# A decoder layer on eight cores: LayerNorm statistics taken beside the writes of the residual, and Newton steps on VectorE in place of Sqrt on ScalarE

## The chip, the cores and the metric

The kernel runs as one program on all 8 cores of a Trainium2 chip. Core b computes one prompt of 2048 positions and 16 of the 128 sample rows; the cores share nothing and don't talk to each other. The metric is the device time of the slowest core, in microseconds (us).

## The reference, cut to what matters

One layer of a decoder, D = 1024, for each of 2048 + 16 rows per core:

```
z = x @ w_in + b_in                  -> u_a (512) | z_b (1024) | gate_a (1024) | gate_b (1024)
y_a = S5 scan of u_a, then GELU;     y_a = y_a * sigmoid(y_a @ w_glu + b_glu)
u_b, v_b = split(gelu(z_b));         v_b = LN(v_b)            # 512 wide
y_b = u_b * (tril(W_s) v_b + b)      # within 128 rows, 4 heads
m   = sigmoid(gate_a) * (y_a @ W_pa) + sigmoid(gate_b) * (y_b @ W_pb)
x1  = LN1(alpha * x + m @ W_o + b_o)                          # 1024 wide
x2  = LN2(alpha * x1 + relu(x1 @ W_up + b_up)^2 @ W_down + b_down
          + sigmoid(x1 @ W_pg + b_pg) * (p @ W_ple))          # 1024 wide
LN(x) = (x - mean) * rsqrt(var + 1e-5) * g + b
```

There are thus three LayerNorms per row: the one of v, LN1 and LN2. Outputs are x2, the final S5 states and the normalised v of the sample rows.

## The kernel before, in words

The program is written out by hand: a small scheduler (`Prog`) appends each instruction to the queue of its engine in the order of the Python code and adds semaphore waits from the keys of the tiles that it reads and writes. Every engine runs its queue strictly in that order. A tile has one key however much of it is touched: all four 128-row chunks of the residual `strm` [128, 4, 1024] share a key, and so do those of `vg4` (v, [128, 4, 512]) and of `x1b4` (the bf16 copy of x1). An instruction that needs the result of the one before it on its own engine waits on a semaphore too.

After a first stage (casts of the weights to bf16 in DRAM, the S5 scan; to about 640 us) the rows are worked through in five blocks, `blocks`: four of 512 rows (`nch` = 4 chunks of 128) and a last one of 16 rows (block 4). In each block, in this order:

- **ub**: four groups of 8 matmuls, each followed by a GELU on ScalarE; then **v**: a group of 8 matmuls per chunk into four PSUM banks, and after the last of them four adds of the bias on VectorE into `vg4`.
- **glu**: four groups m of 4 matmuls, each with a Sigmoid on ScalarE and a multiplication on VectorE.
- **merge, first half**: eight groups m, each of 8 matmuls for the gate (Sigmoid on ScalarE) and 4 for the branch (multiplication on VectorE); PSUM banks are used in turn, so group m needs the bank that group m-2 gave back.
- **spatial mix** (the 128x128 matmuls with N = 128), **merge, second half**, then the product with **w_out** (L969 to L979), whose evictions add the residual into `strm`; then **LN1** (L980), the transposes of `x1b4` (L984), **up** (Relu and square) and **down** with the gated **ple** term, chunk by chunk in two halves of 512 columns. In the ple stage VectorE adds the bias to the down product, adds it into `strm` (`stt`), adds the bias to the ple gate, ScalarE takes the Sigmoid, VectorE multiplies, and GpSimd (POOL) adds the result into `strm`.

LN2 and the store of the result are not done where the block ends. `finish_block` puts their steps into a list, `deferred`, and `tick(3)` takes three of them out after each chunk of v, after each glu group and after each group of the first half of merge in the next block; the steps of the v LayerNorm are put behind them. So the order of instructions around the LayerNorms hangs on how many steps the list has. Before, the LN2 of a full block has 18 steps: 8 `bn_stats`, 4 `bn_aggr`, `rs` (eps, Sqrt, reciprocal, minus mean times rstd), 4 `aff` (scale and shift, times g, plus b) and the store `o_y`.

All weights and stores go through SyncE's (SP's) queue. `wload` brings tiles of 128x512 bf16 (128 KB) into a ring of 28; SP issues the loads in the order of the code, waits for a ring slot to come free, and waits for the last `aff` before the store `o_y` (2 MB in a full block). What stands behind a waiting transfer waits as well. The loads of w_glu are written before the four glu groups, those of the merge after them.

Helpers record most operations: L352 is `tensor_tensor`, L364 `tensor_scalar`, L376 `scalar_tensor_tensor`, L393 `activation`, L402 `matmul`, L157 every DMA.

Of the kernel before, what the change touches and what calls it, by code (L numbers as in the profile page):

```python
# [9 lines left out]
ALU = mybir.AluOpType  # L10
AF = mybir.ActivationFunctionType
# [12 lines left out]
EPS = 1e-5  # L24
# [269 lines left out]
def build_program(shared_shapes, core_shapes):  # L294
    nc = bass.Bass("TRN2", target_bir_lowering=False)
    P = Prog(nc)
# [17 lines left out]
    with st:  # L314
# [24 lines left out]
        R32 = Arena(a32, A32W, "f")  # L339
# [11 lines left out]
        def tt(eng, out, a, b, op):  # L351
            P.op(eng, lambda e: e.tensor_tensor(out=out.ap, in0=a.ap, in1=b.ap, op=op),  # L352
                 reads=[a.key, b.key], writes=[out.key])

        def ts(eng, out, a, s1, s2, op0, op1=None):
            rd = [a.key]
            s1a = s1.ap if isinstance(s1, T) else s1
            s2a = s2.ap if isinstance(s2, T) else s2
            if isinstance(s1, T):
                rd.append(s1.key)  # L360
            if isinstance(s2, T):
                rd.append(s2.key)
            if op1 is None:
                P.op(eng, lambda e: e.tensor_scalar(out=out.ap, in0=a.ap, scalar1=s1a, scalar2=None, op0=op0),  # L364
                     reads=rd, writes=[out.key])
            else:
                P.op(eng, lambda e: e.tensor_scalar(out=out.ap, in0=a.ap, scalar1=s1a, scalar2=s2a, op0=op0, op1=op1),
                     reads=rd, writes=[out.key])

        def stt(eng, out, a, s, b, op0, op1):  # L370
            eng = "dve"
            rd = [a.key, b.key]
            sa = s.ap if isinstance(s, T) else s
            if isinstance(s, T):
                rd.append(s.key)
            P.op(eng, lambda e: e.scalar_tensor_tensor(out=out.ap, in0=a.ap, scalar=sa, in1=b.ap, op0=op0, op1=op1),  # L376
                 reads=rd, writes=[out.key])
# [4 lines left out]
        def act(out, a, func, bias=None, scale=None):  # L382
            rd = [a.key]
            kw = {}
            if bias is not None:
                kw["bias"] = bias.ap if isinstance(bias, T) else bias
                if isinstance(bias, T):
                    rd.append(bias.key)
            if scale is not None:
                kw["scale"] = scale.ap if isinstance(scale, T) else scale  # L390
                if isinstance(scale, T):
                    rd.append(scale.key)
            P.op("act", lambda e: e.activation(out=out.ap, in_=a.ap, func=func, **kw), reads=rd, writes=[out.key])  # L393
# [89 lines left out]
        for bi, (t0, n) in enumerate(blocks):  # L483
            P.dma("pool", xb_s5[bi].ap[:, :, 0:n], dr["xT"][:, t0:t0 + n].rearrange("(k p) n -> p k n", p=128),
                  writes=[xb_s5[bi].key])
# [196 lines left out]
        for ri in range(2):  # L682
            P.op("dve", lambda e, ri=ri: e.tensor_tensor_scan(  # L683
                out=KA.ap[:, ri].rearrange("p q k -> p (q k)"), data0=RHO.ap.rearrange("p q k -> p (q k)"),
                data1=Gp.ap[:, ri].rearrange("p q k -> p (q k)"), initial=0.0, op0=ALU.mult, op1=ALU.add),
                reads=[RHO.key, Gp.key], writes=[KA.key])
# [109 lines left out]
        def wload(nm, k, c0_):  # L796
# [7 lines left out]
        strm = R32.alloc([128, 4, 1024], "strm")  # L804
# [5 lines left out]
        x1b4 = vy_raw.r("p (a b) -> p a b", a=4).k("x1b4")  # L810
# [10 lines left out]
        rl = R32.alloc([128, 512], "rl")  # L821
        stats = R32.alloc([128, 4, 2, 6], "stats"); mv = R32.alloc([128, 4, 2], "mv")
        rstd = R32.alloc([128, 4], "rstd"); nmr = R32.alloc([128, 4], "nmr")
        SB1 = (stats, mv, rstd, nmr)
        SB2 = (R32.alloc([128, 4, 2, 6], "stats2"), R32.alloc([128, 4, 2], "mv2"),
               R32.alloc([128, 4], "rstd2"), R32.alloc([128, 4], "nmr2"))
        tmp1k = R32.alloc([128, 1024], "tmp1k")

        def layer_norm_steps(x3, nch, cw, width, g, b, out_bf3=None, sb=None):
            stats, mv, rstd, nmr = sb or SB1  # L830
            nchk = width // 512
            steps = []
            for c in range(nch):
                for h in range(nchk):
                    steps.append(lambda c=c, h=h: P.op(
                        "dve", lambda e: e.bn_stats(out=stats.ap[0:cw, c, h, :], in_=x3.ap[0:cw, c, h * 512:(h + 1) * 512]),  # L836
                        reads=[x3.key], writes=[stats.key]))
            for c in range(nch):
                steps.append(lambda c=c: P.op(
                    "dve", lambda e: e.bn_aggr(out=mv.ap[0:cw, c, :], in_=stats.ap[0:cw, c, 0:nchk, :]),  # L840
                    reads=[stats.key], writes=[mv.key]))

            def rs():
                ts("dve", rstd[0:cw, 0:nch], mv[0:cw, 0:nch, 1], EPS, None, ALU.add)
                act(rstd[0:cw, 0:nch], rstd[0:cw, 0:nch], AF.Sqrt)
                P.op("dve", lambda e: e.reciprocal(out=rstd.ap[0:cw, 0:nch], in_=rstd.ap[0:cw, 0:nch]),  # L846
                     reads=[rstd.key], writes=[rstd.key])
                stt("dve", nmr[0:cw, 0:nch], mv[0:cw, 0:nch, 0], -1.0, rstd[0:cw, 0:nch], ALU.mult, ALU.mult)
            steps.append(rs)
            for c in range(nch):  # L850
                def aff(c=c):
                    xc = x3[0:cw, c, 0:width]
                    act(xc, xc, AF.Identity, bias=nmr[0:cw, c:c + 1], scale=rstd[0:cw, c:c + 1])
                    tt("dve", xc, xc, g[0:cw, 0:width], ALU.mult)
                    tt("dve", xc, xc, b[0:cw, 0:width], ALU.add)
                    if out_bf3 is not None:
                        act(out_bf3[0:cw, c, 0:width], xc, AF.Copy)
                steps.append(aff)
            return steps

        def layer_norm(x3, nch, cw, width, g, b, out_bf3=None):
            for st_ in layer_norm_steps(x3, nch, cw, width, g, b, out_bf3):
                st_()

        deferred = []
# [10 lines left out]
        def finish_block(t0, n):  # L876
            nch = max(1, n // 128)
            cw = min(n, 128)
            deferred.extend(layer_norm_steps(strm, nch, cw, 1024, bc_g2, bc_b2, sb=SB2))
            deferred.append(lambda: P.dma("sp", o_y[t0:t0 + n, :].rearrange("(c p) d -> p c d", p=cw),  # L880
                                          strm.ap[0:cw, 0:nch, :], reads=[strm.key]))

        pending_finish = None
        for bi, (t0, n) in enumerate(blocks):
# [85 lines left out]
            for half in range(2):  # L970
                hs = slice(half * 512, (half + 1) * 512)
                wo = [wload("w_out", k, half * 512) for k in range(8)]
                for c in range(nch):
# [3 lines left out]
                           k == 0, k == 7, k == 7)  # L977
                    tt("dve", tmp1k[0:cw, hs], ps[0:cw, :], bc_bo[0:cw, hs], ALU.add)
                    stt("dve", strm[0:cw, c, hs], strm[0:cw, c, hs], ALPHA, tmp1k[0:cw, hs], ALU.mult, ALU.add)  # L979
            layer_norm(strm, nch, cw, 1024, bc_g1, bc_b1, out_bf3=x1b4)  # L980
            for c in range(nch):
                for k in range(8):
                    pst = PSB[k % 2]
# [22 lines left out]
            for half in range(2):  # L1006
                hs = slice(half * 512, (half + 1) * 512)
                for kg in range(4):
                    wd = [wload("w_down", kg * 8 + k, half * 512) for k in range(8)]
                    for c in range(nch):  # L1010
                        ps = PS[4 + c]
                        for k in range(8):
                            kk = kg * 8 + k
                            mm(ps[0:cw, :], hid[:, kk, c * 128:c * 128 + cw].k(f"hid{kk}"), wd[k][:, 0:512],
                               kk == 0, kk == 31, k == 7)
                wpl = [wload("w_ple", k, half * 512) for k in range(2)]
                wpg = [wload("w_pg", k, half * 512) for k in range(8)]
                for c in range(nch):
                    ps = PS[4 + c]
                    tt("dve", tmp1k[0:cw, 0:512], ps[0:cw, :], bc_bdn[0:cw, hs], ALU.add)  # L1020
                    stt("dve", strm[0:cw, c, hs], strm[0:cw, c, hs], ALPHA, tmp1k[0:cw, 0:512], ALU.mult, ALU.add)
                    psl = PS[0 + 2 * (c % 2)]
                    for k in range(2):
                        mm(psl[0:cw, :], pTb[:, k, c * 128:c * 128 + cw], wpl[k][:, 0:512], k == 0, k == 1, k == 1)
                    psg = PS[1 + 2 * (c % 2)]
                    for k in range(8):
                        mm(psg[0:cw, :], x1T[:, k, c * 128:c * 128 + cw], wpg[k][:, 0:512], k == 0, k == 7, k == 7)
                    tt("dve", tmp1k[0:cw, 512:1024], psg[0:cw, :], bc_bpg[0:cw, hs], ALU.add)
                    sg_ = sga if c % 2 == 0 else sgc
                    mg_ = mg2 if c % 2 == 0 else mg3  # L1030
                    act(sg_[0:cw, :], tmp1k[0:cw, 512:1024], AF.Sigmoid)
                    tt("dve", mg_[0:cw, :], sg_[0:cw, :], psl[0:cw, :], ALU.mult)
                    tt("pool", strm[0:cw, c, hs], strm[0:cw, c, hs], mg_[0:cw, :], ALU.add)
            pending_finish = (t0, n)
            if DBG["stop"] == "blk%d" % bi:
                finish_block(*pending_finish)
# [38 lines left out]
```

How the kernel before makes its waits and increments, by code:

```python
            def run(e, handle):  # L147
                for kind, payload, deps, extra in self.q[e]:
                    for pid, c in deps:
                        handle.wait_ge(self.sems[pid], c)
                    if kind == "op":
                        ins = payload(handle)
                        if extra:
                            ins.then_inc(self.sems[e], 1)
                    elif kind == "dma":
                        out, in_ = payload
                        handle.dma_start(out=out, in_=in_).then_inc(self.sems[extra], 16)
                for pid, c in final_waits[e]:
                    handle.wait_ge(self.sems[pid], c)
```

## Time and profile before

| what | value |
| --- | --- |
| time before, median of 2 runs | 2109.52 us (2102.42 and 2116.63) |
| the profiled execution's own time | 2099.71 us |
| span of its slowest core (7), from first to last instruction | 2098.2 us |
| spans of the eight cores | 2077.7 to 2098.2 us |
| mean granted TensorE clock, cores | 0.727 to 0.732 |
| busy: TensorE, its weight loads, VectorE, ScalarE, GpSimd | 58%, 26%, 38%, 26%, 9% |
| share of the chain that ended last: PE, VectorE, ScalarE | 45%, 19%, 11% |
| ACT_TABLE_LOAD on ScalarE | 57, 73.1 us |

No engine is near full over the whole span. A block of 512 rows takes about 321 us: the table load ahead of the first ple Sigmoid comes at 907.8, 1228.5, 1549.5 and 1873.6 us. The shares are averages over stages of different kinds, so the stages have to be read one by one.

### The profile page before, as it was taken

The page shows a single profiled execution, that of the slowest core. Times are in us where ns is not written, and L with a number is a line of the kernel's source. Part 1 is how long each engine was busy: PE and PEld are TensorE (multiplying, and loading weights), DVE is VectorE, ACT ScalarE, POOL GpSimd, SP SyncE. Part 2 cuts the span into 40 slices and gives each one's busy share as a digit, 9 for nine tenths or more (in the row PEclk, how much of TensorE's full clock was granted, in tenths as well). Part 3 has the DMA queues.
Part 4 walks back from the last instruction along what each step waited for, and adds up shares of the span by engine and source line. Part 5 has one row for each costly group of instructions (what it writes and reads, how often), then busy time and mean ns, then how long its engine had stood idle before and what let it go on. Part 6 is the DMA issues. An engine that isn't in the chain of part 4 may idle for free.

```text
span 2098.2 us, 26209 instructions; the slowest of 8 cores (2077.7 to 2098.2 us)
## 1 busy us (share of the span) xinstructions
PE 1212.8 (58%) x7992; PEld 539.6 (26%) x7992; DVE 806.2 (38%) x1397; ACT 554.3 (26%) x652; POOL 191.1 (9%) x197
## 2 busy tenths in 40 slices
PE   4100006038883665996574997482998382998255
PEld 1000003014441222442231442131443131443131
DVE  6840882860000453325353324443323345323321
ACT  1000010037872413303413302413301422311321
POOL 4049000000000010000010000010000010001000
PEclk9555555555556886998685998695999686998558
DMA  9999999200006430551640552530542521344476
GB/s 162 110 113 109 110 109 111 31 7 2 2 2 213 118 113 27 154 154 37 186 131 12 151 140 69 185 118 13 147 138 88 185 91 41 121 137 125 152 210 184
DMA packets 189718, 226.15 MB, mean 108 GB/s; under 512 B 23296, under 2 KB 182784, under 8 KB 188208
## 3 DMA queue, kind: packets, MB, share of 16 engines
q1 hardware_dynamic: 180080, 181.24, 29.0%
q0 software_dynamic: 8496, 42.06, 17.6%
q10 hardware_dynamic: 1008, 1.18, 0.3%
q8 instruction: 71, 1.16, 0.2%
q14 instruction: 63, 0.52, 0.1%
HBM read 257.68 MB, written 45.51 MB: 144 GB/s over the span
## 4 chain that ended last, share of the span: by engine, by line
PE 45%; DVE 19%; ACT 11%; issue 7%; POOL 6%; another core or an unknown queue 5%; SPq 4%; DMA 3%; DVEq 1%; ACTq 0%; POOLq 0%
PE ps L402 44%; DVE a L352 15%; ACT a L393 10%; POOL a L352 4%; SPq L157 4%; DMA a<-sc_w_in 2%; ACT L393 2%; DVE a L836 1%; PE ps L984 1%; DVE a L376 1%; DVE a L380 1%; POOL a L364 1%; DVEq L150 1%; DVE a L683 0%
## 5 line engine op out<-in xcount | busy, mean ns | idle before, releaser
L402 PE MATMUL ps<-a 128*128 128x512 bf16 (+5 forms) x7856 | 1179.1, 377 | 700.9 <-DVE a L380 193.4
L402 PEld LDWEIGHTS ps<-a 128*128 128x128 bf16 (+4 forms) x7856 | 525.5, 107 | 1352.0 <-issue 889.1
L352 DVE TENSOR_TENSOR a<-a 128x128 f32<-128x128 f32 (+11 forms) x712 | 442.3, 638 | 600.1 <-ACT a L393 275.7
L393 ACT ACTIVATE a<-a 128x512 f32<-128x512 f32 (+7 forms) x159 | 135.0, 849 | 578.1 <-DVE a L352 559.5
L393 ACT ACTIVATE a<-ps,a 128x512 f32<-128x512 f32 (+2 forms) x300 | 180.3, 604 | 373.8 <-PE ps L402 361.4
L352 POOL TENSOR_TENSOR a<-a 128x544 f32<-128x544 f32 (+5 forms) x122 | 141.9, 1169 | 1363.5 <-DVE a L352 1305.7
L393 ACT ACTIVATE a<-ps 32x512 bf16<-32x512 f32 (+3 forms) x136 | 167.0, 1228 | 220.6 <-PE ps L402 168.3
L352 DVE TENSOR_TENSOR a<-ps,a 128x512 f32<-128x512 f32 (+1 forms) x135 | 93.0, 689 | 284.9 <-PE ps L402 280.6
L393 ACT ACT_TABLE_LOAD x57 | 73.1, 1283 | 366.1 <-DVE a L352 139.2
L352 DVE TENSOR_TENSOR a<-a,ps 128x512 f32<-128x512 f32 (+2 forms) x114 | 69.7, 615 | 207.6 <-ACT a L393 173.3
L984 PE MATMUL ps<-a 128*128 128x128 bf16 (+1 forms) x136 | 33.7, 259 | 169.9 <-ACT a L393 166.0
L376 DVE SCALAR_TENSOR_TENSOR a<-a 128x512 f32<-128x512 f32 (+4 forms) x124 | 78.5, 633 | 34.9 <-POOL a L352 24.3
L836 DVE BATCH_NORM_STATS2 a<-a 128x6 f32<-128x512 f32 (+1 forms) x85 | 58.9, 693 | 19.4 <-POOL a L352 7.5
L984 PEld LDWEIGHTS ps<-a 128*128 128x128 bf16 (+1 forms) x136 | 14.1, 104 | 191.5 <-issue 185.4
L380 DVE COPY a<-ps 128x128 bf16<-128x128 bf16 (+3 forms) x88 | 25.0, 286 | 92.9 <-ACT a L393 39.9
L157 POOL DMA_DIRECT2D a<-ws x1 | 0.6, 578 | 193.6 <-ACT a L393 193.6
L380 POOL CAST a<-a 128x2032 bf16<-128x2032 f32 x1 | 1.9, 1921 | 120.9 <-DVE a L380 120.9
L364 DVE TENSOR_SCALAR a<-a 128x528 f32<-128x528 f32 (+3 forms) x37 | 11.8, 324 | 2.5
L364 POOL TENSOR_SCALAR a<-a 128x544 bf16<-128x544 f32 x8 | 12.5, 1568 | 1.3 <-POOL a L352 1.3
L157 POOL DMA_DIRECT2D sc_w_down<-w_down x16 | 8.1, 514 | 46.0 <-DMA sc_w_in<-w_in 46.0
L846 DVE RECIPROCAL a<-a 128x4 f32<-128x4 f32 (+1 forms) x15 | 2.6, 173 | 25.2 <-ACT a L393 25.2
L840 DVE BATCH_NORM_AGGREGATE a<-a 128x2 f32<-128x12 f32 (+3 forms) x51 | 10.1, 199 | 4.9 <-DVE a L840 0.2
(27 smaller groups left out, 47.2 us busy)
## 6 DMA issues: line engine op xcount, KB each, us to landing
a<-sc_w_up SPq DMA_DIRECT2D x320, 128.0 KB, 3.0
a<-sc_w_down SPq DMA_DIRECT2D x320, 128.0 KB, 2.8
a<-sc_w_in SPq DMA_DIRECT2D x240, 128.0 KB, 3.5
a<-sc_w_out SPq DMA_DIRECT2D x80, 128.0 KB, 3.2
a<-sc_w_pg SPq DMA_DIRECT2D x80, 128.0 KB, 2.7
sc_w_up<-w_up POOLq DMA_DIRECT2D x8, 1024.0 KB, 190.3
sc_w_down<-w_down POOLq DMA_DIRECT2D x16, 512.0 KB, 249.8
a<-x_tok SPq DMA_DIRECT2D x4, 2048.0 KB, 10.2
```

Source lines behind the costliest of these rows:

```text
L150: handle.wait_ge(self.sems[pid], c)
L157: handle.dma_start(out=out, in_=in_).then_inc(self.sems[extra], 16)
L352: P.op(eng, lambda e: e.tensor_tensor(out=out.ap, in0=a.ap, in1=b.ap, op=op), reads=[a.key, b.key], writes=[out.key])
L364: P.op(eng, lambda e: e.tensor_scalar(out=out.ap, in0=a.ap, scalar1=s1a, scalar2=None, op0=op0), reads=rd, writes=[out.key])
L376: P.op(eng, lambda e: e.scalar_tensor_tensor(out=out.ap, in0=a.ap, scalar=sa, in1=b.ap, op0=op0, op1=op1), reads=rd, writes=[out.key])
L380: P.op(eng, lambda e: e.tensor_copy(out=out.ap, in_=a.ap), reads=[a.key], writes=[out.key])
L393: P.op("act", lambda e: e.activation(out=out.ap, in_=a.ap, func=func, **kw), reads=rd, writes=[out.key])
L402: P.op("pe", lambda e: e.matmul(out.ap, lhsT=lhsT.ap, rhs=rhs.ap, start=start, stop=stop, **kw), reads=[lhsT.key, rhs.key], writes=[out.ke ...
L836: "dve", lambda e: e.bn_stats(out=stats.ap[0:cw, c, h, :], in_=x3.ap[0:cw, c, h * 512:(h + 1) * 512]),
L840: "dve", lambda e: e.bn_aggr(out=mv.ap[0:cw, c, :], in_=stats.ap[0:cw, c, 0:nchk, :]),
L846: P.op("dve", lambda e: e.reciprocal(out=rstd.ap[0:cw, 0:nch], in_=rstd.ap[0:cw, 0:nch]), reads=[rstd.key], writes=[rstd.key])
L984: P.op("pe", lambda e, pst=pst, k=k, cw=cw, c=c: e.transpose(pst.ap[:, 0:cw], x1b4.ap[0:cw, c, k * 128:(k + 1) * 128], identb.ap[0:cw, 0:cw]),
```

## The change

The statistics of LN1 and LN2 are taken right behind the write of each 512 columns of `strm`: in the w_out loop after VectorE's last addition, and in the ple loop after GpSimd's. `layer_norm_steps` leaves them out there (`with_stats=False`), so the LN2 of a full block has 10 deferred steps instead of 18. In all three LayerNorms ScalarE's Sqrt is replaced by a reciprocal as a first guess and seven Newton steps on VectorE, and the scale and shift move from ScalarE (Identity with scale and bias) to a `tensor_scalar` on VectorE.

```diff
-        SB1 = (stats, mv, rstd, nmr)
+        SB1 = (stats, mv, rstd, nmr, R32.alloc([128, 4], "vv1"), R32.alloc([128, 4], "tq1"))
...
+        def ln_stat_step(x3, cw, c, h, sb=None):
+            stats = (sb or SB1)[0]
+            P.op("dve", lambda e: e.bn_stats(out=stats.ap[0:cw, c, h, :], in_=x3.ap[0:cw, c, h * 512:(h + 1) * 512]),
+                 reads=[x3.key], writes=[stats.key])
...
             def rs():
-                ts("dve", rstd[0:cw, 0:nch], mv[0:cw, 0:nch, 1], EPS, None, ALU.add)
-                act(rstd[0:cw, 0:nch], rstd[0:cw, 0:nch], AF.Sqrt)
-                P.op("dve", lambda e: e.reciprocal(out=rstd.ap[0:cw, 0:nch], in_=rstd.ap[0:cw, 0:nch]),
-                     reads=[rstd.key], writes=[rstd.key])
-                stt("dve", nmr[0:cw, 0:nch], mv[0:cw, 0:nch, 0], -1.0, rstd[0:cw, 0:nch], ALU.mult, ALU.mult)
+                v_ = vv[0:cw, 0:nch]; y_ = rstd[0:cw, 0:nch]; t_ = tq[0:cw, 0:nch]
+                ts("dve", v_, mv[0:cw, 0:nch, 1], EPS, None, ALU.add)
+                ts("dve", t_, v_, 0.5, 0.5, ALU.mult, ALU.add)
+                P.op("dve", lambda e: e.reciprocal(out=y_.ap, in_=t_.ap), reads=[t_.key], writes=[y_.key])
+                for _ in range(7):
+                    tt("dve", t_, y_, y_, ALU.mult)
+                    tt("dve", t_, t_, v_, ALU.mult)
+                    ts("dve", t_, t_, -0.5, 1.5, ALU.mult, ALU.add)
+                    tt("dve", y_, y_, t_, ALU.mult)
+                stt("dve", nmr[0:cw, 0:nch], mv[0:cw, 0:nch, 0], -1.0, y_, ALU.mult, ALU.mult)
...
-                    act(xc, xc, AF.Identity, bias=nmr[0:cw, c:c + 1], scale=rstd[0:cw, c:c + 1])
+                    ts("dve", xc, xc, rstd[0:cw, c:c + 1], nmr[0:cw, c:c + 1], ALU.mult, ALU.add)
...
-            deferred.extend(layer_norm_steps(strm, nch, cw, 1024, bc_g2, bc_b2, sb=SB2))
+            deferred.extend(layer_norm_steps(strm, nch, cw, 1024, bc_g2, bc_b2, sb=SB2, with_stats=False))
...
                     stt("dve", strm[0:cw, c, hs], strm[0:cw, c, hs], ALPHA, tmp1k[0:cw, hs], ALU.mult, ALU.add)
-            layer_norm(strm, nch, cw, 1024, bc_g1, bc_b1, out_bf3=x1b4)
+                    ln_stat_step(strm, cw, c, half, SB1)
+            for st_ in layer_norm_steps(strm, nch, cw, 1024, bc_g1, bc_b1, out_bf3=x1b4, with_stats=False):
+                st_()
...
                     tt("pool", strm[0:cw, c, hs], strm[0:cw, c, hs], mg_[0:cw, :], ALU.add)
+                    ln_stat_step(strm, cw, c, half, SB2)
```

## Rows read from the trace of the kernel before

**Rows 1.** Two stretches: PE, PEld, DVE, ACT, POOL busy; clock, DMA share, GB/s

```profile
1625.00:1657.00 32.00, 2.45 (x5) 0.54 (x5) 13.43 (x15) 15.64 (x17) 0.00 (x0) 0.51 0.40 116
...
1724.80:1770.00 45.20, 12.41 (x57) 5.42 (x57) 27.78 (x39) 10.67 (x10) 0.00 (x0) 0.69 0.22 73
```

**Rows 2.** Timeline, end of block 2: start, us, engine, line, operation [idle before <-releaser]

```profile
1591.97 7.73 SPq L157 DMA_DIRECT2D a<-sc_w_glu  x4
...
1598.03 4.00 PE L402 MATMUL ps<-a 128*128 128x512 bf16 x10 [2.32 <-DVE a L352]
...
1601.83 0.69 DVE L352 TENSOR_TENSOR a<-a,ps 128x512 f32<-128x512 f32 x1 [0.88 <-ACT a L393]
...
1604.10 0.69 DVE L376 SCALAR_TENSOR_TENSOR a<-a 128x512 f32<-128x512 f32 x1 [0.98 <-POOL a L352]
...
1606.47 0.69 DVE L352 TENSOR_TENSOR a<-a,ps 128x512 f32<-128x512 f32 x1 [0.88 <-ACT a L393]
...
1608.51 13.93 PE L402 MATMUL ps<-a 128*128 128x512 bf16 x56 [2.23 <-ACT a L393]
1608.66 6.27 DVE L836 BATCH_NORM_STATS2 a<-a 128x6 f32<-128x512 f32 x8 [1.51 <-POOL a L352]
```

**Rows 3.** Timeline of block 3, 1620 to 1700 us: deferred LN2, store, merge, spatial mix

```profile
1624.36 0.16 DVE L364 TENSOR_SCALAR a<-a 128x4 f32<-128x4 f32 x1
1624.60 1.28 ACT L393 ACT_TABLE_LOAD   x1 [0.95 <-DVE a L364]
1625.89 0.20 ACT L393 ACTIVATE a<-a 128x4 f32<-128x4 f32 x1
...
1626.74 1.24 ACT L393 ACTIVATE a<-a 128x1024 f32<-128x1024 f32 x1 [0.64 <-DVE a L376]
...
1642.74 0.39 SPq L157 DMA_DIRECT2D o_y<-a  x1
...
1655.88 0.58 PE L402 MATMUL ps<-a 128*128 128x512 bf16 x1 [19.90 <-DMA a<-sc_w_in]
...
1695.01 0.38 PE L402 MATMUL ps<-a 128*128 128x128 bf16 x4 [1.08 <-DVE a L352]
```

**Rows 4.** Timeline of LN1 in block 3

```profile
1749.00 1.24 ACT L393 ACTIVATE a<-a 128x1024 f32<-128x1024 f32 x1 [0.64 <-DVE a L376]
...
1752.99 2.39 ACT L393 ACTIVATE a<-a 128x1024 bf16<-128x1024 f32 x2 [2.75 <-DVE a L352]
```

**Rows 5.** Timeline of block 0, from its first glu Sigmoid to its spatial mix

```profile
683.40 1.28 ACT L393 ACT_TABLE_LOAD   x1 [7.01 <-PE ps L402]
...
700.85 0.16 DVE L364 TENSOR_SCALAR a<-a 128x4 f32<-128x4 f32 x1
...
710.88 0.69 ACT L393 ACTIVATE a<-ps,a 128x512 f32<-128x512 f32 x1
...
717.71 1.25 ACT L393 ACTIVATE a<-ps,a 128x512 f32<-128x512 f32 x2
...
730.68 0.38 PE L402 MATMUL ps<-a 128*128 128x128 bf16 x4 [1.08 <-DVE a L352]
```

**Rows 6.** Timeline of block 4 (16 rows): the store of block 3, the merge behind it

```profile
1962.31 0.39 SPq L157 DMA_DIRECT2D o_y<-a  x1
...
1973.71 0.17 PE L402 MATMUL ps<-a 128*128 128x16 bf16 x1 [11.05 <-DMA a<-sc_w_in]
```

**Rows 7.** Groups of VectorE by shape: busy, mean ns of one | idle before

```profile
L352 DVE TENSOR_TENSOR a<-a 128x16 f32<-128x16 f32 x29 | 4.4, 179 | 1.7
...
L364 DVE TENSOR_SCALAR a<-a 128x528 f32<-128x528 f32 x14 | 5.8, 429 | 1.0
```

**Rows 8.** Timeline of VectorE in the first stage, a run of small operations

```profile
127.32 6.18 DVE L352 TENSOR_TENSOR a<-a 128x16 f32<-128x16 f32 x24
```

**Rows 9.** DMA issues of 1640 to 1662 us: KB, median us to landing

```profile
o_y<-a SPq DMA_DIRECT2D x1, 2048.0 KB, 7.8
```

**Rows 10.** The page's costliest groups: all table loads

```profile
L393 ACT ACT_TABLE_LOAD x57 | 73.1, 1283 | 366.1 <-DVE a L352 139.2
```

More of the change, by code:

```diff
@@ L823, in build_program, with layer_norm_steps @@
         rstd = R32.alloc([128, 4], "rstd"); nmr = R32.alloc([128, 4], "nmr")
-        SB1 = (stats, mv, rstd, nmr)
+        SB1 = (stats, mv, rstd, nmr, R32.alloc([128, 4], "vv1"), R32.alloc([128, 4], "tq1"))
         SB2 = (R32.alloc([128, 4, 2, 6], "stats2"), R32.alloc([128, 4, 2], "mv2"),
-               R32.alloc([128, 4], "rstd2"), R32.alloc([128, 4], "nmr2"))
+               R32.alloc([128, 4], "rstd2"), R32.alloc([128, 4], "nmr2"),
+               R32.alloc([128, 4], "vv2"), R32.alloc([128, 4], "tq2"))
         tmp1k = R32.alloc([128, 1024], "tmp1k")
-        def layer_norm_steps(x3, nch, cw, width, g, b, out_bf3=None, sb=None):
-            stats, mv, rstd, nmr = sb or SB1
+        def ln_stat_step(x3, cw, c, h, sb=None):
+            stats = (sb or SB1)[0]
+            P.op("dve", lambda e: e.bn_stats(out=stats.ap[0:cw, c, h, :], in_=x3.ap[0:cw, c, h * 512:(h + 1) * 512]),
+                 reads=[x3.key], writes=[stats.key])
+        def layer_norm_steps(x3, nch, cw, width, g, b, out_bf3=None, sb=None, with_stats=True):
+            stats, mv, rstd, nmr, vv, tq = sb or SB1
             nchk = width // 512
             steps = []
[L833 to L837, printed above, removed]
+            if with_stats:
+                for c in range(nch):
+                    for h in range(nchk):
+                        steps.append(lambda c=c, h=h: ln_stat_step(x3, cw, c, h, sb))
             for c in range(nch):
```

## Prediction

> **What bounds the kernel now.** I read the spans of the cores, then the page's chain, then the busy time of each engine stage by stage, and then the timeline of the stages in which TensorE stands still. Two of these touch LayerNorms. From 1625 to 1657 us of block 3 TensorE is busy 2.45 of 32 us, and from 1724.8 to 1770 us, w_out and LN1, 12.41 of 45.2 us [rows 1]. In the first, SP's queue decides: the store o_y waits for the last step of the deferred LN2 and is issued at 1642.74; w_in tiles for the merge stand behind it, and the first merge matmul runs at 1655.88, 13.1 us later, released by its DMA [rows 3]. The w_glu tiles, in contrast, were issued before that wait, from 1591.97 [rows 2]. In the second, VectorE and ScalarE take turns on LN1 with nothing beside them. So every microsecond added to these chains is added to the time. The up and down stages hold no LayerNorm work and stay.
>
> **Newton in place of Sqrt.** Before, from the first eps addition (1624.36) to the first scaling (1626.74) it takes 2.38 us, the table load of 1.28 us in it [rows 3]. After, `rs` is 32 instructions on VectorE (eps, halving, reciprocal, 7 x 4, minus mean times rstd), each needing the one before. No row shows a 128x4 chain of this length. Nearest are 24 operations of 128x16 that end 6.18 us after the first starts, 0.26 each [rows 8], and one such takes 0.18 us alone [rows 7]. An operation of 128x4 takes 0.16 [rows 3]; with the gap of about 0.10 that dependent ones show I take 0.266 each, 8.5 us a chain, **6.1 us more**. Bounds: 0.24 (half of the 24 don't need their predecessor, so their mean could be low or the small shape quicker) and 0.28, that is 7.7 to 9.0 us. Sqrt went 15 times, three a block, and all 15 chains turn out to lie on the path, as the parts below show.
>
> **Scaling on VectorE.** ScalarE's 1024-wide Identity took 1.24 us; from its start to that of the copy behind the two multiplications are 3.99 us (1749.00, 1752.99), so these and three hand-overs of 0.1 take 2.75 [rows 4]. tensor_scalar of 528 columns takes 0.429 us [rows 7], against 0.71 for two-tensor operations of that size in the same view, so two columns a cycle; 1024 columns would be 0.69, 512 about 0.42. The rows have immediate scalars, the new ones a column per partition: the other bound is 1.22, one column a cycle. I take 0.69. But scaling can no longer overlap the bf16 copy: by the keys, the next chunk's scaling waits for the copy to have read the tile, as it did before.
>
> **LN1, blocks 0 to 3.** Before, chunk c goes 1.24 + 2.56 + copy 1.06, 5.14 us a chunk with hand-overs, 20.7 us in all (1749.00 to 1769.7; the row of 2.39 us is a copy and the next scaling) [rows 4]. After, 0.79 + 2.65 + 1.16 = 4.6 a chunk, 18.4: 2.3 less. The eight bn_stats behind the w_out loop, 6.3 us (0.79 each, as in [rows 2]), go into the loop; but the loop has no room: VectorE's two operations of 0.8 us already fill TensorE's 1.72 us per chunk. With three, 8 x 2.38 = 19.1 us from the first eviction to the last statistic, against 20.1 before: 1.05 less. LN1 sum: 6.1 - 2.3 - 1.05 = **+2.8 us**, block by block.
>
> **Statistics in the ple loop.** A new wait: bn_stats waits for GpSimd's addition, and the next chunk's additions stand behind it on VectorE. Multiplication to multiplication took 4.64 us (1601.83, 1606.47). In it `stt` waited for GpSimd to 2.27 us after the multiplication; the bias addition had been done under that wait. Now bn_stats starts 2.19 us after it (1606.47 to 1608.66), then 0.79, the addition 0.79, and `stt` starts at 3.77: **+1.5 us a chunk** [rows 2]. TensorE is two chunks ahead (chunk 3 at 1598.03 waited for the multiplication of chunk 1), so half 0 loses 1.5 us and then runs into 158 free matmuls. It gets back 1.3: the first ple Sigmoid no longer has to reload its table, since no Sqrt came between. Net +0.2. In half 1 the last multiplication slips by three chunks, 4.5 us; so does the ScalarE Gelu behind its Sigmoid, for which TensorE waits at 1608.51 [rows 2].
>
> **The hand-over to blocks 1 to 3** is where most is decided. LN2 now has 10 steps, and the v loop ticks 12 times: all of LN2 and the store o_y fall into the v loop, ahead of the w_glu loads on SP and ahead of v's evictions on VectorE. In block 3 that reads: last statistic at 1608.66 + 4.5 + 0.79 = 1613.95; four bn_aggr 1.15; rs 8.5; four times 0.79 + 2.65 = 13.7; o_y at 1637.4, 5.3 us sooner than 1642.74. But now w_glu waits behind it. First merge tile after o_y: 13.1 us, with 0.9 MB ahead and with it [rows 3]; the store alone takes 7.8 [rows 9]. For 0.5 MB I take 11.5 us (8.5 to 13), the first glu Sigmoid at 1648.9. TensorE, done with v by 1627, stands still for that long. The v LayerNorm is then ticked just as in block 0, where first glu Sigmoid to spatial mix is 47.3 us (683.40 to 730.68) [rows 5]. That stretch itself grows: `rs` and two `aff` lie between 700.85 and the second merge Sigmoid at 710.88, 10.0 us. After: 8.5 + 2 x (0.52 + 1.58 + 0.73) = 14.2, 4.1 more, although a Sqrt load and a reload (1.3 each) are gone. The next, to 717.71, is 6.8 before and 6.9 after. So **+4.2**, and TensorE waits for those Sigmoids to give back banks. Spatial mix at 1648.9 + 47.3 + 4.2 = 1700.4 against 1695.01 [rows 3]: **+5.4 us** a hand-over, everything since the ple stage in it.
>
> **Block 4** (16 rows) lives on SP's queue. Before, the 12 tiles of the first merge group were issued ahead of o_y (1962.31), the rest behind it; the second group begins at 1973.71 [rows 6]. After, o_y falls into the third glu group, ahead of all of them, and o_vs (the v output) between the first and the second group. VectorE: last statistic 4.5 later, first glu multiplication at about 1943, bn_aggr, rs and four `aff` to 1966; then the vg4 statistics, rs 8.5 and `aff` until 1978.4, when o_vs frees SP; 0.5 us later w_pa, the first w_in tile lands near 1984.5: **+10.8**. Its LN1 and the last LN2 at the end of the program gain 0.8 of statistics and 0.55 of scaling each and lose 6.1: +4.8 each. Sum +20.4. The tiles' prefetch (28) doesn't cover LN1: it was full before.
>
> **Sum.** Block 0: 4.2 + 2.8 + 0.2 = 7.2. Blocks 1 to 3: 3 x (5.4 + 2.8 + 0.2) = 25.2. Block 4: 20.4. Together **+53 us**. The profiled execution, 2099.7, would become 2153; the median of the runs shown is 9.8 us above it, so by that the forecast is **2162 us, 2.5% slower**.
>
> **A rule on table loads.** Of 57 loads [rows 10] I count 28 after. The load at 1624.60 takes 1.28 us and its ACTIVATE starts at 1625.89, 1.29 us later [rows 3]: nothing is hidden behind it. The Trainium skill, "ScalarE: Activation LUTs", What ACT_TABLE_LOAD costs, puts a switch at 1283 ns and a drain of 1380 more. An estimate from that page would give the 29 loads left out 40 us more than I do and the sum +13; by that rule the trace agrees on the load alone.
>
> **A rule on small operations.** The same skill, "VectorE: DVE Perf Modes", The DRAIN you can't avoid, says that chaining VectorE operations can't skip the drain between them and that their number is what to save. The gaps of about 0.1 us in [rows 3, 8] agree. It speaks against 32 operations in place of 4.
>
> **Rivals.**
> 1. Not slower: the small operations are issued at their bare duration or less. 480 of them (15 x 32) lie on the path. Break-even is 53 / 480 = 0.11 us less each, a pitch of 0.156; below that the kernel is faster, at it 2109. For it: nothing queues between them. Against: 24 of 128x16 in 6.18 us [rows 8]. 6%.
> 2. The w_glu tiles (in block 4 the first w_in tiles) overtake the store, and its 7.8 us [rows 9] are not waited for. Four hand-overs times 8 are 32 us less: 2130. For it: 16 DMA engines share both. Against: the 13.1 us of [rows 3]. 15%.
> 3. tensor_scalar with scalars from a tile runs one column a cycle: 0.53 more per 1024-wide scaling (four each in LN1 and LN2 of four blocks, 17 us) and 0.27 per 512-wide (16, 4.3 us), 1 more in block 4: 2185. 13%.
> 4. A table switch costs more than its load, somewhere that I haven't read: in the rows' terms, idle ScalarE time of about 1.4 us behind each of the 29. 2122. Against: 1.29 us from load to ACTIVATE [rows 3]. 3%.
>
> The forecast has 63%, with its own range of 2145 to 2178 (pitch 0.24 to 0.28: -12 to +7; the landing of w_glu 4 x 1.5 to 3 us either way). The range that should hold 8 in 10 takes in rivals 2 and 3 to the most part: **2128 to 2186**. A measurement of this kernel tells from no change what is over about 2%, here 42 us, so 2152: slower by more than that 68% (rival 3 and most of the forecast), within 29% (the forecast's low end, rivals 1, 2 and 4), faster by more 3%.
>
> **What would show it.** Chains of 31 small L352/L364 operations at 0.26 to 0.27 us; three Sqrt loads a block gone, 28 loads in all; ple multiplications 6.1 us apart; in the next block o_y ahead of w_glu on SP, some 20 us of idle TensorE before glu, released by the DMA of w_glu, and then merge without the wait for w_in; spatial mix 5 us later; LN1's TensorE gap about 3 us longer; block 4 longer by 20. It would be wrong if w_glu lands at once behind the store, if VectorE's chain is quicker than its gaps say, or if the granted clock in the merge, 0.8 before, moves with the new pause.

## The result and the profile after

The changed kernel takes 2163.56 us (median of 11 runs, 2160.98 to 2166.02) against 2101.67 us before: ratio 1.0285, 95% interval 1.0264 to 1.0307, so 60 us slower (0.0285 x 2101.67). The forecast was +53 us and 2.5%, for 2162 us. The forecast started from the two runs of the kernel before that were shown ahead of it, with a median of 2109.52 us; all ten have a median of 2101.67, and those run beside the experiments 2098.6 to 2100.9. From 2101.67, 53 us more would have given 2155. So the increase was forecast 7 us too small, and a base 8 us too high covered it: that the total came out within 2 us is luck. In some executions the cores of a die run at a lower granted clock, which takes up to 6% longer (one of before at 2215.58 us); the ratios leave these out.

The page of the changed kernel, its span line and four of its costliest groups (line, engine, operation, tiles, count | busy, mean ns | idle before, releaser):

```profile
span 2160.8 us, 27020 instructions; the slowest of 8 cores (2146.0 to 2160.8 us)
...
L832 DVE BATCH_NORM_STATS2 a<-a 128x6 f32<-128x512 f32 (+1 forms) x85 | 58.9, 693 | 61.1 <-POOL a L352 51.3
...
L367 DVE TENSOR_SCALAR a<-a 128x4 f32<-128x4 f32 (+4 forms) x173 | 57.2, 331 | 54.6 <-ACT a L393 22.4
L393 ACT ACT_TABLE_LOAD x28 | 35.9, 1283 | 151.6 <-PE ps L402 140.8
```

The three parts of the change are all there: 28 table loads for 57 [rows 10], a new group at L367 (`tensor_scalar` with two scalars) that holds one operation of each Newton step and the scaling, and bn_stats that now wait 51.3 us in all for GpSimd.

**The ple loop.** Timeline of the end of block 1 (start, us, engine, line, operation; in brackets the idle time before it and what ended it), to be laid beside [rows 2]:

```profile
1298.64 0.69 DVE L352 TENSOR_TENSOR a<-a,ps 128x512 f32<-128x512 f32 x1 [0.88 <-ACT a L393]
...
1299.47 3.73 PE L402 MATMUL ps<-a 128*128 128x512 bf16 x10 [3.64 <-DVE a L352]
1300.83 0.69 DVE L832 BATCH_NORM_STATS2 a<-a 128x6 f32<-128x512 f32 x1 [1.51 <-POOL a L352]
...
1302.22 0.69 DVE L376 SCALAR_TENSOR_TENSOR a<-a 128x512 f32<-128x512 f32 x1
...
1304.59 0.69 DVE L352 TENSOR_TENSOR a<-a,ps 128x512 f32<-128x512 f32 x1 [0.88 <-ACT a L393]
```

Multiplication to multiplication is 5.95 us (1298.64, 1304.59), 1.31 more than the 4.64 before; `stt`, which adds the down product into `strm`, starts 3.58 us behind the multiplication instead of 2.27. It waits for nothing any more, since the wait for GpSimd has moved to bn_stats. TensorE's wait for chunk 3 goes from 2.32 to 3.64 us.

**The hand-over.** The same timeline further on, block 2, beside [rows 3]:

```profile
1314.78 0.17 DVE L364 TENSOR_SCALAR a<-a 128x4 f32<-128x4 f32 x1
1315.06 0.17 DVE L367 TENSOR_SCALAR a<-a 128x4 f32<-128x4 f32 x1
1315.33 0.18 DVE L852 RECIPROCAL a<-a 128x4 f32<-128x4 f32 x1
1315.61 0.43 DVE L352 TENSOR_TENSOR a<-a 128x4 f32<-128x4 f32 x2
...
1323.77 0.81 DVE L367 TENSOR_SCALAR a<-a 128x1024 f32<-128x1024 f32 x1 [0.46 <-DVE a L376]
1324.68 2.55 DVE L352 TENSOR_TENSOR a<-a 128x1024 f32<-128x1024 f32 x2
...
1338.11 0.39 SPq L157 DMA_DIRECT2D o_y<-a  x1
1338.59 4.15 SPq L157 DMA_DIRECT2D a<-sc_w_glu  x4
...
1347.23 3.43 PE L402 MATMUL ps<-a 128*128 128x512 bf16 x8 [24.12 <-DMA a<-sc_w_glu]
1349.42 1.28 ACT L393 ACT_TABLE_LOAD   x1 [32.38 <-PE ps L402]
```

First comes LN2's chain of small operations (1314.78 to 1323.77, 9.0 us, 0.46 of it one gap), then the four scalings, then the store, and only behind it the four w_glu loads. TensorE stands for 24.12 us, released by their DMA. Before, it stood for 19.90 us ahead of merge and was released by w_in [rows 3].

**The v LayerNorm in the merge.** Same timeline, 1365 to 1402 us, beside [rows 5]:

```profile
1365.86 0.16 DVE L364 TENSOR_SCALAR a<-a 128x4 f32<-128x4 f32 x1
...
1380.26 0.67 ACT L393 ACTIVATE a<-ps,a 128x512 f32<-128x512 f32 x1
1381.08 4.31 PE L402 MATMUL ps<-a 128*128 128x512 bf16 x12 [10.85 <-ACT a L393]
...
1388.36 12.42 PE L402 MATMUL ps<-a 128*128 128x512 bf16 x56 [2.98 <-ACT a L393]
...
1401.86 0.38 PE L402 MATMUL ps<-a 128*128 128x128 bf16 x4 [1.08 <-DVE a L352]
```

From eps to the second merge Sigmoid are 14.4 us (1365.86 to 1380.26), 10.0 before and 14.2 forecast. TensorE waits 10.85 us for that Sigmoid, which gives back its PSUM bank.

**LN1.** Timeline of block 2, beside [rows 4]:

```profile
1430.67 0.69 DVE L352 TENSOR_TENSOR a<-ps,a 128x512 f32<-128x512 f32 x1 [2.20 <-PE ps L402]
...
1447.90 0.69 DVE L832 BATCH_NORM_STATS2 a<-a 128x6 f32<-128x512 f32 x1
...
1449.94 0.17 DVE L364 TENSOR_SCALAR a<-a 128x4 f32<-128x4 f32 x1
...
1458.57 0.81 DVE L367 TENSOR_SCALAR a<-a 128x1024 f32<-128x1024 f32 x1
...
1462.14 1.06 ACT L393 ACTIVATE a<-a 128x1024 bf16<-128x1024 f32 x1 [34.66 <-DVE a L352]
1463.30 0.81 DVE L367 TENSOR_SCALAR a<-a 128x1024 f32<-128x1024 f32 x1 [1.26 <-ACT a L393]
...
1477.90 0.50 PE L996 MATMUL ps<-a 128*128 128x128 bf16 x2 [35.24 <-ACT a L393]
```

The 32 small operations take 8.63 us (1449.94 to 1458.57), 0.27 each. A chunk's scaling waits 1.26 us for the bf16 copy of the chunk before it, as the keys demand. From one scaling to the next it is 4.73 to 4.78 us, 5.14 to 5.41 before; from the first scaling to the end of the last copy it is 19.0 us (1458.57 to 1477.54), 20.7 before.

**Block 4.** Timeline, beside [rows 6]:

```profile
2007.94 0.39 SPq L157 DMA_DIRECT2D o_y<-a  x1
...
2019.13 0.35 SPq L157 DMA_DIRECT2D o_vs<-a  x1
...
2025.40 0.17 PE L402 MATMUL ps<-a 128*128 128x16 bf16 x1 [1.27 <-DMA a<-sc_w_in]
```

The second merge group, the second half of merge's first eight, starts at 2025.40, 102.0 us behind the second down half (1923.38), against 92.6 before (1973.71 less 1881.07): 9.4 more.

Where the time came from. The blocks are parted at the start of the second down half (TensorE's first matmul behind its wait; before 915.30, 1236.02, 1557.02, 1881.07; after 923.13, 1257.14, 1588.86, 1923.38). The two profiled cores differ by 0.6 us at the first glu Sigmoid (683.40, 682.81):

| stretch, us | before | after | more | forecast |
| --- | --- | --- | --- | --- |
| block 0, from its first glu Sigmoid | 231.9 | 240.3 | 8.4 | 7.2 |
| to block 1 | 320.7 | 334.0 | 13.3 | 8.4 |
| to block 2 | 321.0 | 331.7 | 10.7 | 8.4 |
| to block 3 | 324.1 | 334.5 | 10.5 | 8.4 |
| block 4 and the end | 217.1 | 237.4 | 20.3 | 20.4 |
| sum | | | 63.2 | 52.8 |

63.2 less the 0.6 is the difference of the spans, 2160.8 - 2098.2 = 62.6.

### The profile page after: what moved, and what is told of

It is laid out like the page before. It is cut to its first block, busy times and chain, and to the rows that moved or that the text cites. A ratio compares the mean times of both kernels' runs of the same rounds, so it can differ in the third digit from the quotient of the medians.

```text
span 2160.8 us, 27020 instructions; the slowest of 8 cores (2146.0 to 2160.8 us)
## 1 busy us (share of the span) xinstructions
PE 1219.5 (56%) x7992; PEld 541.8 (25%) x7992; DVE 910.3 (42%) x1883; ACT 458.3 (21%) x557; POOL 191.4 (9%) x197
## 4 chain that ended last, share of the span: by engine, by line
PE 39%; DVE 25%; issue 10%; ACT 8%; POOL 6%; another core or an unknown queue 4%; SPq 4%; DMA 2%; DVEq 1%; ACTq 0%; POOLq 0%
PE ps L402 38%; DVE a L352 18%; ACT a L393 7%; POOL a L352 4%; SPq L157 4%; DVE a L367 3%; DVE a L376 2%; DMA a<-sc_w_glu 1%; DVEq L150 1%; PE ps L996 1%; DVE a L380 1%; DMA a<-sc_w_in 1%; POOL a L364 1%; ACT L393 1%
## 5 line engine op out<-in xcount | busy, mean ns | idle before, releaser
L352 DVE TENSOR_TENSOR a<-a 128x4 f32<-128x4 f32 (+14 forms) x1027 | 492.6, 491 | 595.0 <-ACT a L393 233.2
L393 ACT ACTIVATE a<-a 128x512 f32<-128x512 f32 (+5 forms) x93 | 76.0, 818 | 927.7 <-DVE a L352 921.1
L832 DVE BATCH_NORM_STATS2 a<-a 128x6 f32<-128x512 f32 (+1 forms) x85 | 58.9, 693 | 61.1 <-POOL a L352 51.3
L367 DVE TENSOR_SCALAR a<-a 128x4 f32<-128x4 f32 (+4 forms) x173 | 57.2, 331 | 54.6 <-ACT a L393 22.4
L393 ACT ACT_TABLE_LOAD x28 | 35.9, 1283 | 151.6 <-PE ps L402 140.8
L845 DVE BATCH_NORM_AGGREGATE a<-a 128x2 f32<-128x12 f32 (+3 forms) x51 | 10.1, 199 | 4.7
```

The costliest lines, as they stand in the source:

```text
L832: P.op("dve", lambda e: e.bn_stats(out=stats.ap[0:cw, c, h, :], in_=x3.ap[0:cw, c, h * 512:(h + 1) * 512]), reads=[x3.key], writes=[stats. ...
```

## The experiments

Theory A is that of the prediction: the small operations are all on the path, and the order costs a little by itself. Theory B puts the loss on the order, the store ahead of the w_glu loads. All ratios are to the kernel before, run on the same chip; what one version has over another is the difference of two ratios times 2100 us.

**The three parts, each alone on the kernel before.** a_newton has the new `rs` with old statistics and scaling.

```diff
-                act(rstd[0:cw, 0:nch], rstd[0:cw, 0:nch], AF.Sqrt)
+                ... reciprocal of 0.5 v + 0.5, then 7 x (tt, tt, ts, tt), all "dve"
```

> The kernel before with the Newton chain alone: statistics and scaling stay where they were, the deferred list keeps its 18 steps. Theory A (the chains of 32 small VectorE operations lie on the path, 0.27 us each): three full hand-overs +6.2 each at the store, the v LayerNorm +6.4 in four blocks, LN1 +6.2 in four blocks, -1.3 in four blocks for the table reload that the ple stage loses, block 4 about +23. Sum +80 to +87 us, ratio 1.039. Rival B (the loss comes from the order, the store ahead of the w_glu loads): no more than +25 us here, ratio below 1.012.

Measured 1.0349 (1.0306 to 1.0392), 73 us. Theory B, which allowed 1.012 at most, is out as the main cause. In this version's trace w_glu is issued ahead of the store again, and TensorE waits for w_in behind it:

```profile
1299.75 8.20 SPq L157 DMA_DIRECT2D a<-sc_w_glu  x4
...
1355.85 0.39 SPq L157 DMA_DIRECT2D o_y<-a  x1
1368.28 0.58 PE L402 MATMUL ps<-a 128*128 128x512 bf16 x1 [20.62 <-DMA a<-sc_w_in]
```

Newton alone costs more than the whole change. It costs less than the 80 to 87 us expected, whose lower end lies at the edge of the interval (64 to 82). By the second down halves of the profiled executions it is 72 us, and most of what is missing lies in the stretches to blocks 2 and 3, 13.3 and 10.8 us for 17.5 each (6.2 + 6.4 + 6.2 - 1.3).

b_stats has the moved statistics alone:

```diff
                     stt("dve", strm[0:cw, c, hs], strm[0:cw, c, hs], ALPHA, tmp1k[0:cw, hs], ALU.mult, ALU.add)
+                    ln_stat_step(strm, cw, c, half, SB1)
...
                     tt("pool", strm[0:cw, c, hs], strm[0:cw, c, hs], mg_[0:cw, :], ALU.add)
+                    ln_stat_step(strm, cw, c, half, SB2)
```

> The kernel before with the statistics moved alone, Sqrt and scaling on ScalarE. Theory A: LN1 gains about 2 us a block, the ple loop loses 1.3 us in half 0 and 3.9 in half 1, the store goes out at nearly the time of the changed kernel since Sqrt must wait behind the Gelus of ub, w_glu waits behind it, block 4 about +4: sum +10 us, ratio 1.005 (1.000 to 1.010). Rival B (the order is the loss): +30 us or more, ratio above 1.014.

Measured 1.0011 (0.9979 to 1.0044): no difference that can be told, and theory B's 1.014 is out. TensorE does wait for w_glu behind the store here too (23.60 us); that wait has taken the place of the one for w_in. This isn't yet the price of the new order alone, since the same edit makes LN1 shorter: TensorE stands 30.2 to 30.3 us ahead of its transposes (L991) instead of 32.6 to 32.9. i_nonewton and j_sqrt_late, below, differ only in where LN2's statistics are.

```profile
1314.76 0.39 SPq L157 DMA_DIRECT2D o_y<-a  x1
1325.91 3.57 PE L402 MATMUL ps<-a 128*128 128x512 bf16 x8 [23.60 <-DMA a<-sc_w_glu]
```

c_scale has the scaling on VectorE alone:

```diff
-                    act(xc, xc, AF.Identity, bias=nmr[0:cw, c:c + 1], scale=rstd[0:cw, c:c + 1])
+                    ts("dve", xc, xc, rstd[0:cw, c:c + 1], nmr[0:cw, c:c + 1], ALU.mult, ALU.add)
```

> The kernel before with the scaling on VectorE alone (0.81 us for 1024 columns against 1.24 on ScalarE). Theory A: LN1 -1.4 us in four blocks, the store 1.6 us sooner in four hand-overs, block 4 and the end -0.8: sum -13 us, ratio 0.994. Rival: the bf16 copy no longer overlaps the next scaling and eats it, ratio 1.000.

Measured 0.9943 (0.9916 to 0.9969), 12 us faster as expected; the rival's 1.000 is out. The three parts add up: 3.49 + 0.11 - 0.57 = 3.0% against the 2.85% measured together.

**The changed kernel without one part.** i_nonewton puts Sqrt and its three neighbours back:

> The changed kernel with Sqrt and the four operations of before in place of the Newton chain; moved statistics and VectorE scaling stay. Theory A: the two parts add up, +2 and -13 us against before, ratio 0.995; the Newton chain then costs the changed kernel about 72 us in place. Rival (moved statistics and Newton belong together, since a Sqrt in the v loop waits behind the Gelus of ub): the store goes out later, ratio 1.000 or more.

Measured 0.9971 (0.9938 to 1.0004). The Newton chain thus costs the changed kernel 3.1%, 66 us, give or take 8. Theory A's 0.995 and the rival's 1.000 both lie inside the interval, and the rival saw one thing rightly. Timeline of this version's LN2 chain in block 2, where it falls into the v loop:

```profile
1288.20 0.17 DVE L364 TENSOR_SCALAR a<-a 128x4 f32<-128x4 f32 x1
1290.47 1.28 ACT L393 ACT_TABLE_LOAD   x1
1291.76 0.20 ACT L393 ACTIVATE a<-a 128x4 f32<-128x4 f32 x1
1292.07 0.18 DVE L851 RECIPROCAL a<-a 128x4 f32<-128x4 f32 x1 [3.70 <-ACT a L393]
```

VectorE waits 3.70 us for its Sqrt, where it waits 1.68 in LN1 of the kernel before; the 2.0 us more go to ScalarE's Gelus, which stand ahead of the table load.

f_late puts LN2's statistics back into the deferred list:

```diff
-            deferred.extend(layer_norm_steps(strm, nch, cw, 1024, bc_g2, bc_b2, sb=SB2, with_stats=False))
+            deferred.extend(layer_norm_steps(strm, nch, cw, 1024, bc_g2, bc_b2, sb=SB2))
...
-                    ln_stat_step(strm, cw, c, half, SB2)
```

> The changed kernel with LN2's statistics put back into the deferred list (18 steps again, the store behind the w_glu loads, no bn_stats in the ple loop). Theory A: the ple loop gives back 1.3 us in half 0, the hand-over only 1 to 2 us, since the store then goes out some 5 us later than before; block 4 gives back about 5: -12 us against the changed kernel, ratio 1.023. Rival (the order is the loss): the whole of the hand-overs comes back, -35 us, ratio 1.012.

Measured 1.0252 (1.0235 to 1.0269), 7 us better than the changed kernel, give or take 6. That holds theory A's 12 us, and is far from theory B's 35.

**The price of one small operation.** e_newton3 takes three Newton steps, so the four last corrections of rstd are left out:

```diff
-                for _ in range(7):
+                for _ in range(3):
```

> The changed kernel with 3 Newton steps for 7: 16 small operations less in each of 15 chains, 240 in all. Theory A (all chains on the path at 0.268 us an operation): -64 us against the changed kernel, and about 6 us more where the merge gets its granted clock back, so -64 to -70, ratio to before 0.997 (0.994 to 1.000). Rival (only LN1 and the last LN2 are on the path, the other chains hide behind the DMA and the merge): 6 chains of 4.3 us, -26 us, ratio 1.017.

Measured 1.0028 (0.9999 to 1.0056). By the ratios that is 54 us less than the changed kernel, give or take 8 (the half widths 0.0022 and 0.0028 together), 0.22 us for each of 240 operations. By the profiled executions it is 60.1 us of span, and the first stage ended 3.6 us later in this one (first glu Sigmoid at 686.44 for 682.81), so 63.7, or 0.265 each. Both exclude the rival's 26 us: the small operations lie on the path, nearly all of them. The 6 us that a recovering clock in the merge was expected to add didn't come: its last stretch in block 0 still takes 13.85 us (721.35 to 735.20) at a granted clock of 0.88.

**The w_glu loads ahead of the store.** d_hoist:

```diff
             wv = [wload("w_in", k, 1024) for k in range(8)]
+            wg = [wload("w_glu", k, 0) for k in range(4)]
...
-            wg = [wload("w_glu", k, 0) for k in range(4)]
```

> The changed kernel with the four w_glu loads issued ahead of the v loop, so ahead of the store. Theory A: glu starts where v ends, the first merge matmul moves from 22.8 us behind the store to about 13 us (then w_in behind the store decides): 9 us less in three hand-overs, nothing in block 4, -27 us against the changed kernel, ratio to before 1.017. Rival: the Gelus of v wait for VectorE's LN2 anyway and the merge tiles for the store, so no more than 4 us in all come back, ratio 1.026 or more.

Measured 1.0157 (1.0117 to 1.0198), 27 us (1.28%) less than the changed kernel, give or take 10, as theory A had it. Its hand-over to block 2:

```profile
1314.43 1.02 PE L402 MATMUL ps<-a 128*128 128x512 bf16 x4 [1.34 <-ACT a L393]
1326.39 0.39 SPq L157 DMA_DIRECT2D o_y<-a  x1
...
1334.83 1.87 PE L402 MATMUL ps<-a 128*128 128x512 bf16 x4 [19.37 <-ACT a L393]
1341.15 0.59 PE L402 MATMUL ps<-a 128*128 128x512 bf16 x1 [4.46 <-DMA a<-sc_w_in]
```

Glu starts ahead of the store, and the first merge matmul runs 14.8 us behind it (1326.39 to 1341.15) instead of 22.8 in the changed kernel (1338.11 to 1360.87). What limits now are the Gelus of v: they wait for v's bias additions, which stand behind LN2 on VectorE (19.37 us of idle TensorE). Then it is w_in.

**Versions that beat both.** g_short_hoist has d_hoist's loads and a chain of 14 operations: three steps y = (y*y*v - 3c*c) * y, whose factors c are divided out once.

```diff
+                ck = 1.0
+                for _ in range(3):
+                    tt("dve", t_, y_, y_, ALU.mult)
+                    tt("dve", t_, t_, v_, ALU.mult)
+                    stt("dve", y_, t_, -3.0 * ck * ck, y_, ALU.add, ALU.mult)
+                    ck = -2.0 * ck ** 3
+                ts("dve", y_, y_, 1.0 / ck, None, ALU.mult)
```

> The changed kernel with a chain of 14 operations for 32 (three Newton steps of three operations, the factors gathered into one at the end) and the w_glu loads ahead of the v loop. Theory A: 15 x 18 x 0.268 = -72 us for the chains, up to -28 for the loads, together -90 to -100 against the changed kernel, ratio 0.985. Rival (the two share what they give back, since both shorten the same pause ahead of glu): -75, ratio 0.994.

Measured 0.9835 (0.9814 to 0.9856), 2062.88 us, 95 us less than the changed kernel: the two gains, 72 us expected for the chain and 27 measured for the loads, add up.

h_short_late has the short chain and LN2's statistics in the deferred list (the diffs of g_short_hoist, without the loads, and of f_late):

> The changed kernel with the chain of 14 operations and LN2's statistics back in the deferred list. Theory A: -72 and -12 us against the changed kernel, ratio 0.990. Rival: the pause ahead of merge is set by the DMA alone and the ratio is that of the 3-step kernel less the ple loop, 0.996.

Measured 0.9937 (0.9917 to 0.9956), 73 us less than the changed kernel instead of 84. That lies between theory A and the rival, and the interval holds neither. The short chain's 72 us are there, f_late's 7 can't be seen any more.

k_sqrt_hoist is i_nonewton with d_hoist's loads:

> The same with the w_glu loads ahead of the v loop. Theory A: -28 us as in the changed kernel; a Sqrt with its table load and reload, 2.4 + 1.3 us, costs what 14 small operations cost, 3.8, so ratio 0.982, the same as the short chain with these loads within 0.003. Rival (every table switch taken off ScalarE is worth more than its time, since the Sigmoids and Gelus queue behind it): the short chain stays ahead by 1% or more, ratio 0.993.

Measured 0.9816 (0.9797 to 0.9835), 2060.63 us, the fastest, though the 0.2% to g_short_hoist aren't clear of the noise (0.3%). The rival's 1% is out: taking the table switches off ScalarE is worth nothing beyond their own time. j_sqrt_late and h_short_late, a pair that differs in the same way, say the same with 0.9918 and 0.9937.

j_sqrt_late is f_late with Sqrt:

> The kernel before with VectorE scaling and LN1's statistics in the w_out loop; Sqrt stays and LN2's statistics stay in the deferred list. Theory A: -12 us as for the scaling alone and 4 x 2.2 us for LN1's statistics, ratio 0.990, so what k_sqrt_hoist has over it, 0.8%, is what the early store is worth once w_glu doesn't wait for it. Rival (the short list is worth nothing by itself and all of the gain is LN1's): the same ratio as k_sqrt_hoist, 0.982.

Measured 0.9918 (0.9896 to 0.9939). i_nonewton, which differs only in having LN2's statistics in the ple loop, is 0.5% slower, 11 us, give or take 8: so LN2's early statistics with their new order cost time by themselves. That fits b_stats, where LN1's gain of four times 2.4 us stands against it. With the loads ahead as well, k_sqrt_hoist has 1.0% over j_sqrt_late, 21 us: that is what LN2's early end is worth once w_glu doesn't stand behind its store. In the changed kernel this was hidden, since the same order put some 27 us of waiting for w_glu in its place (d_hoist). The loads ahead of the v loop with late statistics weren't run; there they were issued ahead of the store anyway.

## Why the prediction was right

The mechanism was right: the small operations on the path make the loss, and the scaling gives a little of it back. One term was too small, the hand-over, by 10 us in three blocks; that the total still came within 2 us is owed to the base (see the result).

- **What bounds** (the store and the loads behind it; LN1 with nothing beside it). Shown: every edit that moved these chains moved the time (a_newton, c_scale, d_hoist, e_newton3).
- **Newton, 0.266 us an operation, all 15 chains on the path.** 8.63 us in LN1 for the 8.5 forecast. For the 240 operations left out, e_newton3 gives 54 us by ratio, give or take 8, and 64 by trace, for 64 expected. Rival 1 (0.156 us) is out.
- **Scaling.** 1024 columns take 0.81 us, 0.12 above the 0.69 and well under the bound of 1.22: rival 3 is out. c_scale's 12 us were expected once that number was known.
- **LN1, +2.8.** The stretch from w_out to the transposes is 45.1 to 45.3 us before and 47.4 to 47.8 after: +2.3 to +2.6. Statistics gave back 2.1 us rather than 1.05, since the bias addition starts 0.61 us behind bn_stats, not 0.79 (the loop of 19.1 us took 17.9, against 20.0 before); the scaling gave back 1.8 for 2.3 (19.0 us against 20.7). With 6.25 for Newton that is +2.4.
- **ple loop, +1.5 a chunk and 1.3 back.** It was 1.31 a chunk; the stretch from the transposes to the second down half grew by 0.2 to 0.4 us for the 0.2 forecast.
- **Block 4, +20.4.** +20.3 in all. The parts fit less well: the second merge group came 9.4 us later for 10.8, so the stretch behind it grew by 10.9 for 9.6.
- **The hand-over, +5.4: the step that was too small.** From the second down half to w_out it was +10.6, +7.9 and +7.7. The chain was right where it was read: in block 3 the store left 81.0 us behind the second down half (80.4 forecast), and the first glu Sigmoid followed in 11.9 (11.5). Two things were missing. The first is the base. I took 1695.01 of block 3 for all three blocks, but before, the stretch to w_out is 164.8 and 165.1 us into blocks 1 and 2 against 167.7 into block 3, so 2.9 and 2.6 us more are lost there. The second is TensorE's clock in the merge, for which I took block 0 as it was before. Here are two windows of block 0 before: from the matmul behind merge's long wait (6.08 us, after 10.75) to the one behind its last wait, and from there to the spatial mix (columns as in [rows 1]; the seventh number from the left, ahead of the DMA share, is the granted clock):

```profile
711.71:718.52 6.81, 5.28 (x12) 1.66 (x13) 3.40 (x5) 3.35 (x6) 0.00 (x0) 0.56 0.05 14
718.52:730.68 12.16, 11.08 (x57) 5.24 (x58) 4.68 (x8) 3.18 (x5) 0.00 (x0) 1.00 0.47 129
```

and the same two after, with the second of block 3 after:

```profile
714.87:722.15 7.28, 4.61 (x12) 1.52 (x13) 4.46 (x7) 1.98 (x4) 0.00 (x0) 0.73 0.19 53
722.15:735.95 13.80, 12.72 (x57) 5.61 (x58) 4.68 (x8) 3.18 (x5) 0.00 (x0) 0.88 0.34 96
...
1721.86:1735.71 13.85, 12.77 (x57) 5.64 (x57) 4.68 (x8) 3.19 (x5) 0.00 (x0) 0.88 0.34 99
```

The same matmuls take 1.64 us longer at a granted 0.88 of 2.4 GHz instead of 1.00; 12% of 13.80 is 1.66. In the window ahead of it, which holds only 12 matmuls, the clock went the other way, from 0.56 to 0.73, and gained nothing (6.81 and 7.28 us). It looks as if part of the time at the lower level had moved from a stretch with waits into one without. The prediction named this as something that would show it wrong, but gave it no term. In block 3 the sum now closes: 5.4 forecast, 0.6 for the store, 0.4 for the Sigmoid, 2.5 for the stretch from it to the spatial mix (54.0 us for 51.5, 1.7 of it in this window), and 1.2 came back, since the 103 matmuls behind the spatial mix took 24.08 us for 25.32 before; together 7.7. Block 0, where no base of another block comes in, missed by 1.2.

  What decides where the lower level falls stays open. It isn't the length of that long wait alone: h_short_late has before's (5.91 us for 6.08) and still 0.88 there, c_scale and k_sqrt_hoist have the shortest (5.66, 5.65) and the longest stretch (15.08 us at 0.80), and b_stats has 6.41 and 12.16 us as before. The versions with the scaling on VectorE or with Newton all have the longer stretch.
- **Rival 2** (w_glu overtakes the store) is out: from the first w_glu issue (1338.59) to the matmul that it released (1347.23) it is 8.6 us, and in block 4 from the store (2007.94) to the first merge matmul (2018.07) 10.1. **Rival 4** (a table switch costs more than its load) is out too: k_sqrt_hoist and g_short_hoist differ by 26 switches and by 0.2%.
- **The rule on table loads** (Trainium skill, "ScalarE: Activation LUTs", What ACT_TABLE_LOAD costs) adds a drain of 1.38 us to each load of 1283 ns. In i_nonewton's rows the ACTIVATE starts 1.29 us behind the start of its load, and the two fastest versions' times leave no room for the 36 us (1.7%) that 26 of these drains would be, an estimate from the Trainium skill's figure. The runs agree with it on the load, and show no drain as lost time here.

## What to carry to other kernels

A table load looks dear (1.28 us, and the same again for the reload), but it is cheap beside a long chain of dependent operations on [128, 4]: at 0.27 us each, some 14 of them already cost what a Sqrt with its load and reload costs. Before a deferred list is made shorter, write down the new order of every queue that it feeds; here a store slid ahead of four loads and hid a gain of 1%. When a stall is costed for several blocks, read the base in each block, since the same stretch differed by 3 us from block to block.

## What the runs showed of the hardware

- tensor_scalar of 1024 fp32 columns with two scalars read per partition took 0.81 us, and 0.55 for 512. The 512 columns more took 0.26 us, half of the 0.54 that they take in a two-tensor operation (1.23 and 0.69 us). That is 0.12 to 0.13 us above the 0.69 and 0.42 estimated from the row with immediate scalars.
- A VectorE operation that doesn't need the one before it can start while that one is still counted as busy: the bias addition starts 0.61 us after a bn_stats that takes 0.69. One that needs it starts about 0.10 us after its end (`stt` at 1431.47, behind an addition that ends at 1431.36).
- A switch of ScalarE's table took its load and no more: in the changed kernel an ACTIVATE ends at 1351.40, the load starts at 1351.42, and the next ACTIVATE at 1352.71, 1.29 us later.
- Loads of 128 KB issued right behind a store of 2 MB on the same queue released their first matmul 8.6 us after their issue (1338.59 to 1347.23).
